# Masking a head's own key tiles with GpSimd selects, ahead of its other attention steps

## The edit

The own key tiles of a head become the first step of its unit in place of the last. The mask matmuls and their matrix are gone; two selects on GpSimd set the masked part of the exponentials to zero in SBUF. The value products of the own step are issued after those of the next step, except in the first chunk, where a unit has only that step. The scaling, the turn of finished heads and GpSimd's root come one step later. In FFN 1 the weights are waited for in smaller groups, and the first chunk's down projection goes through the 22 tiles in the outer loop with four banks at a time, with transposes for the second chunk between its second half's matmuls. Ahead of everything TensorE makes 64 transposes of the identity, whose result nothing reads. In the projections one norm on GpSimd comes a slot later.

```diff
@@ -73,8 +72,9 @@
 class Ffn:
-    WGRP = (((0, 1), (1, 2), (2, 4), (4, 7), (7, 11), (11, 16), (16, 22)),
+    WGRP = (((0, 1), (1, 2), (2, 4), (4, 6), (6, 8), (8, 11), (11, 15), (15, 22)),
             ((0, 3), (3, 8), (8, 15), (15, 22)))
+    DGRP = ((((0, 4), (4, 12), (12, 22)), ((0, 8), (8, 16), (16, 22))), (((0, 22),), ((0, 22),)))
     def __init__(self, nc, p, K, F, src, dst, w13d, w2d, fgd):
         self.nc, self.p, self.K, self.F = nc, p, K, F
...
@@ -240,9 +241,15 @@
             e.dma_start(out=self.w13(f), in_=self.w13d[:, f, :, :, :]).then_inc(self.s_wg[n], 16)
     def pool_down(self, e, h):
-        for f in range(0, NFF, 4):
-            fe = min(f + 4, NFF)
-            e.dma_start(out=self.W2[h][:, f:fe, :], in_=self.w2d[:, h, f:fe, :]).then_inc(self.s_w2[h], 16)
+        for k, (a, b) in enumerate(self.dgrp[h]):
+            for f in range(a, b, 4):
+                fe = min(f + 4, b)
+                e.dma_start(out=self.W2[h][:, f:fe, :], in_=self.w2d[:, h, f:fe, :]).then_inc(self.s_w2[h][k], 16)
+
+    def down_here(self, e, h, k):
+
+        a, b = self.dgrp[h][k]
+        e.wait_ge(self.s_w2[h][k], 16 * ((b - a + 3) // 4))
     def pool_norm(self, e, g):
         F, K, c = self.F, self.K, slice(g - self.g0, g - self.g0 + 1)
...
@@ -298,6 +305,35 @@
                               identity=self.K.ident[:, :])
         ins.then_inc(F.tp, 1)
+    def down_bank(self, i, q):
+
+        if i == 0:
+            return (self.py[0], self.py[1], self.pa[0], self.pa[1], self.pb[0], self.pb[1], self.py[0], self.py[1])[q]
+        return self.py[q % 2]
+
+    def pe_down_first(self, e):
+
+
+        F = self.F
+        for h in range(2):
+            for f in range(NFF):
+                for k, (a, b) in enumerate(self.dgrp[h]):
+                    if a == f:
+                        self.down_here(e, h, k)
+                if h == 0:
+                    if f == 0:
+                        e.wait_ge(F.sil, NFF)
+                    e.wait_ge(F.aT, f + 1)
+                for s in range(4):
+                    if h == 1 and f == 0 and s >= 2:
+                        e.wait_ge(F.xadd, s - 1)
+                    ins = mm(e, self.down_bank(0, 4 * h + s)[:, :], self.aT(f)[:, s * 128:(s + 1) * 128], self.W2[h][:, f, :],
+                             f == 0, f == NFF - 1)
+                    if f == NFF - 1:
+                        ins.then_inc(F.py, 1)
+                if h == 1 and f in (10, 13, 16, 19):
+                    self.pe_transposes(e, 4 + (f - 10) // 3)
+
     def pe_body(self, e, between):
         F = self.F
...
@@ -311,18 +347,25 @@
                             e.wait_ge(self.s_wg[w], 16 * (b - a))
                 if n >= 2:
                     e.wait_ge(F.sil, n - 1)
+                if i == 1 and f < 2:
+                    e.wait_ge(F.xadd, 3 + f)
                 for k in range(8):
                     ins = mm(e, self.pa[n % 2][:, :], self.w13(f)[:, 0, k, :], self.hT[:, k, :], k == 0, k == 7)
                 ins.then_inc(F.pa, 1)
                 if n >= 2:
                     e.wait_ge(F.aT, n - 1)
+                if i == 1 and f < 2:
+                    e.wait_ge(F.xadd, 5 + f)
                 for k in range(8):
                     ins = mm(e, self.pb[n % 2][:, :], self.w13(f)[:, 1, k, :], self.hT[:, k, :], k == 0, k == 7)
                 ins.then_inc(F.pb, 1)
+            if i == 0:
+                self.pe_down_first(e)
+                continue
             for q, (s, h) in enumerate(self.pairs(i)):
                 m = 8 * i + q
                 if i == self.i0 and s == 0:
-                    e.wait_ge(self.s_w2[h], 16 * 6)
+                    self.down_here(e, h, 0)
                 if m >= 2:
                     e.wait_ge(F.xadd, m - 1)
                 for f in range(NFF):
...
@@ -333,9 +376,6 @@
                 ins.then_inc(F.py, 1)
                 if self.last_chunk(i):
                     between(q)
-                elif i == 0:
-                    for g in ((4, 5), (6, 7))[q - 6] if q >= 6 else ():
-                        self.pe_transposes(e, g)
...
@@ -412,14 +452,12 @@
     def dve_second(self, e, q):
-        if q == 5:
+        if q == 3:
             self.dve_norm(e, 4)
             self.dve_norm(e, 5)
-        if q == 6:
             for g in (4, 5):
                 self.dve_evac(e, g)
                 self.dve_norm(e, g + 2)
-        if q == 7:
             self.dve_evac(e, 6)
             self.dve_evac(e, 7)
...
@@ -452,7 +490,7 @@
                 e.wait_ge(F.py, 8 * i + q + 1)
                 if h == 0 and self.p:
                     e.wait_ge(self.s_xr[gl % self.NX], 16 * (gl // self.NX + 1))
-                e.scalar_tensor_tensor(out=xr[:, hs], in0=self.py[q % 2][:, :], scalar=0.5, in1=xr[:, hs],
+                e.scalar_tensor_tensor(out=xr[:, hs], in0=self.down_bank(i, q)[:, :], scalar=0.5, in1=xr[:, hs],
                                        op0=ALU.mult, op1=ALU.add).then_inc(F.xadd, 1)
                 if not nxt:
                     between(q)
...
@@ -704,7 +742,7 @@
                                 op1=ALU.add).then_inc(self.s_gm, 1)
                 e.wait_ge(self.s_gm, y + 1)
                 e.tensor_tensor(out=self.gr[:, y, :], in0=self.gm[:, y, :], in1=K.mhalf[:, :], op=ALU.pow).then_inc(self.s_gr, 1)
-            g = self.next_at(T, 8)
+            g = self.next_at(T, 9)
             if g is not None:
                 self.pool_norm(e, g)
             y = self.tile_at(T, 2)
...
@@ -1029,20 +1067,30 @@
         self.steps, self.end = [], []
         for u in range(8 * NCH):
             c = u // 8
+            j = 4 * c
+            self.steps.append((u, ((j, 0, 0), (j + 1, 128, 512), (j + 3, 384, 896), (j + 2, 256, 1024)), 1280))
             j = 0
             for w in self.SPLIT[c]:
                 self.steps.append((u, tuple((j + k, 0, 512 * k) for k in range(w)), 512 * w))
                 j += w
-            self.steps.append((u, ((j, 0, 0), (j + 1, 128, 512), (j + 3, 384, 896), (j + 2, 256, 1024)), 1280))
             self.end.append(len(self.steps) - 1)
         self.N = len(self.steps)
+
+        self.values = []
+        for n, (u, parts, a1) in enumerate(self.steps):
+            own = parts[0][0] == 4 * (u // 8)
+            self.values.append([] if own and u >= 8 else [n])
+            if n and self.values[n - 1] == []:
+                self.values[n].append(n - 1)
+        order = [k for v in self.values for k in v]
+        self.pv_done = [order.index(n) + 1 for n in range(self.N)]
         self.unit_at = {n: u for u, n in enumerate(self.end)}
         self.up_at = {8 * NCH - 8 + h: r for h, r in enumerate(((0, 1), (1, 2), (2, 3), (3, 5), (5, 6), (6, 7), (7, 8)))}
-        self.y_at = {self.end[u] + 2: u for u in range(8 * NCH)}
+        self.y_at = {self.end[u] + 3: u for u in range(8 * NCH)}
         self.yT_at = {}
         for p in range(4 * NCH - 1):
-            n = self.end[2 * p + 1] + 3
+            n = self.end[2 * p + 1] + 4
             while n in self.yT_at or self.steps[n + 2][2] > 1024:
                 n += 1
             self.yT_at[n] = p
...
@@ -1211,6 +1259,14 @@
+    def pool_mask(self, e, n, u):
+
+        P = self.PT[n % 3]
+        e.wait_ge(self.s_P, n + 1)
+        for t, b in ((P[:, :].rearrange("p (b q) -> p b q", q=512)[:, :, 0:128], 3), (P[:, 896:1024], 1)):
+            e.affine_select(out=t, in_=t, pattern=[[0, b], [1, 128]], compare_op=ALU.is_ge, fill=0.0, base=0,
+                            channel_multiplier=-1).then_inc(self.s_M, 1)
+
     def pool_root(self, e, u):
         e.wait_ge(self.s_ss, u + 1)
         if u >= 4:
...
@@ -1219,8 +1275,11 @@
     def pool_body(self, e, after):
         for n in range(self.N):
-            if n in self.unit_at:
-                self.pool_root(e, self.unit_at[n])
+            u, parts, a1 = self.steps[n]
+            if parts[0][0] == 4 * (u // 8):
+                self.pool_mask(e, n, u)
+            if n - 1 in self.unit_at:
+                self.pool_root(e, self.unit_at[n - 1])
             if n in self.sq_at:
                 after.pool_norm(e, after.g0 + self.sq_at[n])
             if n in self.unit_at and self.unit_at[n] in self.up_at:
...
@@ -1249,13 +1309,10 @@
             e.wait_ge(self.s_yf, self.yf_at[n])
         for j, q0, o in parts:
             w = 512 - q0
-            diag = j >= 4 * c
             if n < 2:
                 e.wait_ge(P.s_ev, P.ev_upto(NCH - 1, min(17 + o // 512 + 3 * n, 20)))
             ins = mm(e, pS[:, o:o + w], self.keys(j // 4)[:, h, (j % 4) * 128:(j % 4 + 1) * 128], qc[0:70, h, q0:512],
-                     True, not diag)
-            if diag:
-                ins = mm(e, pS[:, o:o + 128], self.K.ident[:, :], self.K.tri[:, :], False, True)
+                     True, True)
         ins.then_inc(self.s_S, 1)
     def pe_values(self, e, n):
...
@@ -1265,12 +1322,15 @@
             e.wait_ge(self.P.s_yst, NSUB)
         if parts[0][0] == 0 and u >= 1:
             e.wait_ge(self.s_Ocp, u)
```

(29 more changed lines are left out.)

## The program it belongs to

```python
def trunk_block(x):                       # x: (8, 4096, 1024) float32
    x = x + 0.5 * swiglu(rmsnorm(x), w1, w3, w2)          # D_FF 2816
    x = x + hybrid_mixer(rmsnorm(x))
    x = x + 0.5 * swiglu(rmsnorm(x), v1, v3, v2)
    return rmsnorm(x)

def hybrid_mixer(h):                      # one input projection, two mixers
    u, v_s, q, k, v_a, f = split(h @ w_in)
    y_a = gelu(u) * (block_mix(layernorm(gelu(v_s))) + b)  # 128-row blocks, 8 heads
    F = cumsum(log_sigmoid(f + b_f))
    logits = q @ k.T / 8 + F[t] - F[s]    # 8 heads of 64
    y_b = softmax(where(s <= t, logits, -inf)) @ v_a
    return grouprmsnorm(concat(y_a, y_b)) @ w_out
```

## Baseline

| what | before |
|---|---|
| time, median of 3 (us) | 2768.31 (2767.97 to 3161.61) |
| profiled execution: its time / its span, slowest core (us) | 2765.78 / 2764.2 |
| busy share PE / ACT / DVE / POOL | 96% / 36% / 32% / 13% |
| 0 to 25 us: PE busy (matmuls) | 8.51 us (46) |
| 25 to 105 us: PE busy (matmuls) | 73.53 us (334) |
| 172 to 815 us, FFN 1: PE busy (matmuls) | 639.91 us (2922) |
| 910 to 1250 us, projections: PE busy | 319.00 us |
| 1350 to 1450 us, attention: PE / ACT busy | 92.52 / 90.28 us |
| 1550 to 1650 us, attention: PE / ACT busy | 93.19 / 93.88 us |
| 2000 to 2700 us, FFN 2: PE busy (matmuls) | 696.58 us (3180) |

### Profiler output for the unedited kernel

One profiled execution on the slowest core, in us unless ns is written; L12 is line 12 of the kernel. 1 busy time (PEld: TensorE's weight loads), 2 busy tenths in 40 slices (PEclk: granted clock), 3 DMA queues, 4 the chain that ended last, 5 costly groups with the idle time before them and its releaser, 6 DMA issues.

```text
span 2764.2 us, 44265 instructions; the slowest of 8 cores (2759.0 to 2764.2 us)
## 1 busy us (share of the span) xinstructions
PE 2653.5 (96%) x16292; PEld 1297.3 (47%) x16584; DVE 898.0 (32%) x1387; ACT 982.5 (36%) x1235; POOL 347.6 (13%) x533
## 2 busy tenths in 40 slices
PE   6999999999999999999999999989999999999998
PEld 3444444444444444445555555544444444444443
DVE  2122222222221477776432222232232322323222
ACT  1110201202111255455899999942112111121211
POOL 3000000000000244343111000120000000100000
PEclk9999999999999999999999999999999999999999
DMA  9812021120111755647422222488220302303111
GB/s 165 164 46 77 8 69 39 39 77 17 60 39 46 154 132 157 164 109 187 122 76 78 70 71 93 125 172 167 81 75 33 107 28 81 89 19 107 31 46 54
DMA packets 175042, 239.77 MB, mean 87 GB/s; under 512 B 94704, under 2 KB 130160, under 8 KB 174320
## 3 DMA queue, kind: packets, MB, share of 16 engines
q1 hardware_dynamic: 105680, 183.35, 21.5%
q0 software_dynamic: 14240, 39.93, 9.1%
q10 hardware_dynamic: 54912, 13.64, 2.6%
HBM read 187.81 MB, written 68.03 MB: 93 GB/s over the span
## 4 chain that ended last, share of the span: by engine, by line
PE 83%; ACT 7%; issue 3%; POOL 3%; DMA 2%; DVE 2%; ACTq 0%; DVEq 0%; POOLq 0%; another core or an unknown queue 0%; SPq 0%
PE C_pb L33 11%; PE C_py L33 11%; PE A_py L33 11%; PE C_pa L33 11%; PE A_pa L33 10%; PE A_pb L33 10%; PE B_pP L33 6%; PE D_pS L33 6%; ACT D_PT L1349 6%; PE D_pO L33 3%; PE D_pY L33 2%; DMA A_W<-f1w 2%; POOL B_gr L706 1%; POOL A_W L240 0%; POOL B_rstd L679 0%
## 5 line engine op out<-in xcount | busy, mean ns | idle before, releaser
L1349 ACT ACTIVATE D_PT<-D_pS 128x1536 bf16<-128x1536 f32 (+2 forms) x400 | 494.7, 1301 | 46.7 <-PE D_pS L33 43.0
L380 ACT ACTIVATE A_sil<-A_pa 128x512 f32<-128x512 f32 x176 | 105.1, 597 | 737.0 <-PE A_pa L33 734.1
L33 PE MATMUL A_pa<-A_hT,A_W 128*128 128x512 bf16 x1379 | 331.4, 380 | 11.6 <-DMA A_W<-f1w 6.1
L33 PE MATMUL A_pb<-A_hT,A_W 128*128 128x512 bf16 x1380 | 330.0, 379 | 1.5
L33 PE MATMUL A_py<-A_W2h,A_aT 128*128 128x512 bf16 x1379 | 304.3, 379 | 1.5
L442 DVE TENSOR_TENSOR A_aT<-A_sil,A_pb 128x512 bf16<-128x512 f32 x176 | 121.0, 687 | 489.5 <-PE A_pb L33 489.5
L380 ACT ACTIVATE C_sil<-C_pa 128x512 f32<-128x512 f32 x176 | 104.9, 596 | 448.2 <-PE C_pa L33 448.1
L33 PE MATMUL C_py<-C_W2h,C_aTa 128*128 128x512 bf16 x1003 | 230.4, 379 | 1.1
L33 PE MATMUL C_pb<-C_hT,C_W13a 128*128 128x512 bf16 x942 | 225.2, 379 | 0.9
L33 PE MATMUL C_pa<-C_hT,C_W13a 128*128 128x512 bf16 x940 | 224.7, 379 | 1.1
L33 PEld LDWEIGHTS D_pO<-D_V,D_PT 128*128 128x128 bf16 x4224 | 178.5, 97 | 91.7 <-issue 17.8
(11 more groups left out here) (139 smaller groups left out, 2583.7 us busy)
## 6 DMA issues: line engine op xcount, KB each, us to landing
A_xin<-x SPq DMA_DIRECT2D x32, 512.0 KB, 8.1
x1s<-A_xin SPq DMA_DIRECT2D x32, 512.0 KB, 2.6
B_xin<-x1s SPq DMA_DIRECT2D x32, 512.0 KB, 7.2
D_xres<-x1s SPq DMA_DIRECT2D x32, 512.0 KB, 4.1
x2s<-D_xres SPq DMA_DIRECT2D x32, 512.0 KB, 3.0
C_xin<-x2s SPq DMA_DIRECT2D x32, 512.0 KB, 8.2
C_xres<-x2s SPq DMA_DIRECT2D x32, 512.0 KB, 3.5
out<-C_xres SPq DMA_DIRECT2D x32, 512.0 KB, 2.6
```

Of the source, the lines that this page charges most:

```text
L33: return e.matmul(out, lhsT=lhsT, rhs=rhs, start=first, stop=last)
L380: e.activation(out=self.sil[n % 2][:, :], in_=self.pa[n % 2][:, :], func=AF.Silu).then_inc(F.sil, 1)
L1349: e.activation(out=self.PT[n % 3][:, 0:a1], in_=self.pS[n % 2][:, 0:a1], func=AF.Exp).then_inc(self.s_P, 1)
```

## Expected

Attention was taken as bound by ScalarE's exponentials and TensorE alternating, with ScalarE's work of about 500 us as floor. Terms 20 - 4 + 8 + 1 + 4 gave about 29 us of 2768: 2740 us, 2722 to 2764 in 8 of 10 cases.

## Timing with the edit

The edit hardly moved the run time (+0.4%).

The changed kernel takes 2780.36 us (median of 6, from 2776.7 us) against 2768.14 us for the kernel before; the ratio is 1.004, 95% interval 1.0028 to 1.0052. By that ratio it is about 11 us slower (8 to 14), where 28 us less had been forecast.

What follows compares the result with a forecast made beforehand.

Steps and rivals of the forecast that it cites:

- ScalarE's 33.0 us of idle time before the own-tile exponentials: Attention: with own tiles first and no mask matmuls, most of the 33.0 us was to return, say 20 us.
- the whole stage's idle time for headroom: Attention: ScalarE idle 46.7 us before its exponentials; its remaining work of about 500 us caps the gain near 40 us.
- The selects: Attention, GpSimd: selects over 384 and 128 columns were estimated at about 1 us together, with about 2.5 us available.
- a loss of 4 us: Attention, first eight heads: value products still wait for the masks on GpSimd, about 4 us lost.
- Finer weight groups and the reordered down projection: Beginning, FFN 1: following the weights as they land and transposing earlier should return about 8 us.
- the 4.0 us booked as waits for the second chunk's input: Beginning: TensorE was said to wait 4.0 us for the second chunk's input, beside 6.1 us for weights.
- The dummy transposes: Beginning, TensorE: unread transposes ahead of everything should return at most 1 or 2 us; 1 in the sum.
- One norm on GpSimd a slot later: Projections: TensorE waits 15.2 us for a chain through GpSimd; moving one norm gives back perhaps 4 us.
- A slower end: Whole kernel: about 2840 us if selects take some 4 us a head; slower by over 2% had chance 0.04.

## Review

### Why the prediction was wrong

The main cause: the change carries two small misplacements of about 10 us each, and pays its one real gain in attention back in the same loop. With the last weight group split in two, the changed kernel takes 2767.28 us (0.9978 of the kernel before, interval 0.9958 to 0.9997); with a head's scaling moved one step earlier, 2768.27 us (0.9996; 0.9986 to 1.0005); unaltered it takes 2780.36 us (1.004; 1.0028 to 1.0052). The two together were not run. In attention from the third chunk on, where most of the gain was forecast, nothing is left of it: 496.8 us as a median of the cores, against 493.2 before.

- **Most of ScalarE's 33.0 us of idle time before the own-tile exponentials was to come back, say 20.** This step failed. That idle time fell by 6.3 us only, and 17.5 us of idle time appeared before the other exponentials. The masks on GpSimd need time, so the own tiles' value products were put off by a step; TensorE then makes only scores in the own step and 22 value products at once in the next, and the exponentials wait for it: 27.3 us for buffers still held by value products, 10.9 of them in the second chunk. A fourth buffer brought these waits down to 3.9 us, but ScalarE then waited as much longer for scores, 51.5 us in place of 27.4. With selects and delay left out, the third to eighth chunks took 483.7 us as a median of the cores. So own tiles first and the dropped mask matmuls are together worth 9.5 us there against the kernel before, not 20, and selects and delay cost 13.1 us. The share of the delay alone was not measured; TensorE waited for selects only in the first chunk, which speaks for the delay. The prediction took the whole stage's idle time for headroom: in the sixth chunk of the kernel before ScalarE was busy 82.77 of 86.90 us, so at most 4 us were to be had there.
- **The selects were to take about 1 us, covered by the step's delay except in the first eight heads, at a loss of 4 us.** Right: 0.547 and 0.327 us, waits for selects in the first chunk only, 3.7 us more for that chunk, and 3.4 us back when it was masked in PSUM. Keeping TensorE busy there with unread products, so that its clock stayed at full, gave 0.6 us while the waits for selects stayed: they were the cost for the most part.
- **What the prediction left out: the scaling of a finished head one step later.** It named the masks and not this line. In the second chunk, where a head has three steps, the scaling falls behind the next head's copy, square and sum on VectorE. TensorE's turn (the transposes of finished heads) stands for it up to 1.3 us. After the three longer stands, of 0.9 to 1.3 us, the granted clock fell to 0.50 for some us (means of 0.73 to 0.93 over 5 us), and the chunk took 40.3 us instead of 34.6. With the scaling one step earlier it took 33.6 us, at a clock of 1.00 from about 1307 us on. The Trainium skill's page "TensorE: Matmul & The Clock Gate" says that VectorE takes its instructions strictly in order (section "Architectural detail: the array is 16× 32×32, not 1× 128×128"); the timeline agrees, with the scaling at 1313.83 us, behind three operations that began at 1312.29. The same page tells of a kernel in which short stands between groups of matmuls make the clock swing between its two levels (section "A second HAM failure mode: psum-queue depth-cycling"). The clock, read in stretches of 5 us, agrees: the swing came with stands of about 1 us and went with them, though not every such stand was followed by a fall (see the last section).
- **Finer weight groups and the reordered down projection were to return about 8 us in the beginning.** Wrong in sign: 5.7 us were lost up to the projections. The early groups became finer, but the last one grew from six tiles to seven. TensorE no longer lost time early, ran ahead of the transfers, and then stood 8.0 us until all seven tiles had landed, with its clock down for the next eight matmuls. With that group split into three and four tiles its longest wait for weights was 1.1 us and the projections began at 941.4 us, 5.4 us earlier than before the change: the mechanism was sound and 8 us was the right order, but the edit as written undid it. One reading was off too: of the 4.0 us booked as waits for the second chunk's input, 1.6 us was the wait for the first chunk's, which stayed.
- **The dummy transposes were to bring 1 or 2 us at most.** The trace speaks for a loss: they held TensorE until 16.6 us, when the first real tile had been ready since 14.4. From the end of that tile's normalization to the first matmul of FFN 1 it took 7.9 us on every core before, and 7.9 to 10.5 after (median 9.2). Nor did they speed that start up: its first eight matmuls took 3.57 us against 3.38. They were not tried alone.
- **One norm on GpSimd a slot later was to give back 4 us in the projections.** Right in kind, the size was off: the stage took 326.2 us instead of 334.4, as TensorE's wait behind that chain fell from 15.2 to 7.7 us. It is the only edit in that stage.
- **A slower end was expected only if the selects took some 4 us a head.** It did end slower, but the selects took 0.87 us.

### What to carry to other kernels

A change of "n steps later" has to be counted out in the chunk with the fewest steps: a delay that is free among ten steps lands behind the next unit's work where a unit has three. When waits for a stream of weights are made finer, look at the last group too: what is saved earlier can be waited for there. And a latency that is hidden by putting work off one step may not be free if the engine that takes the work has no room in that next step; look at the load step by step, and take the headroom from the chunk, not from the stage.

### What the runs showed of the hardware

- In the second chunk of the changed kernel TensorE's granted clock fell from 1.00 to 0.50 after each of three stands of 0.9 to 1.3 us before the turns at 1314.4, 1324.4 and 1334.4 us, and the swing went away with the stands. It is no rule of single stands: with masks left out and the values in their own step, on core 0, two stands of 1.07 us (before 1306.4 and 1324.3 us) left it at 1.00 and one of 0.77 us (before 1314.6 us) was followed by 0.50.
- Yet the clock was not always the cost. With 128-column products filling the first chunk it stayed at 1.00 there, and the chunk took 15.3 us instead of 15.9, while TensorE still waited 5.1 us for selects.
- GpSimd's select over 384 bf16 columns of 128 partitions took 0.547 us and over 128 columns 0.327 us, less than the root of a 128x4 tile on the same engine (1.013 us).
